# Output product of a hybrid block in float32: classical scheme, or Strassen's with weight sums on VectorE

## What was changed

The 16 row tiles of `merged` and `w_out` are paired (t with t + 8), the 512 positions are cut into two halves of 256 and the 2,048 output columns into halves of 1,024. Each 2x2 block product is made of seven products instead of eight. There are four column groups of 2 x 256 columns and eight row pairs in each, 32 units; a unit has seven products (`ORDER`) of two 128-position tiles, each three matmuls of 128x128 by 128x256, and the seven sums over the eight units of a group are held in seven of the eight banks. The numbers of the products in the code are 1 to 7. The sums of activations (`merged_sums`, `sraw`) are made on GpSimd, the sums of weights (`weight_sums`) on VectorE. VectorE and GpSimd combine the seven banks in `hrow`, into which `x` is loaded directly. In the last group, products 3 and 2 leave the units and run afterwards, for one 128-position tile after the other (`last_row`), with their weights split separately (`last_hi`, `last_lo`). The third branch's operands go to `uh` and `ul` instead of `gh` and `gl`; `merged` is filled in the order of the pairs. The core of the diff:

```diff
+QC = 256
+GROUPS = D // (2 * QC)
+UNITS = GROUPS * KW
+ORDER = (1, 2, 3, 6, 7, 4, 5)
+FIRST = (3, 2, 6, 4, 5, 1, 7)
+SHARED = (1, 6, 7, 4, 5)
+PIECE = {1: 0, 3: 1, 2: 2, 5: 3, 7: 4, 6: 5, 4: 6}
+Y_PART = slice(3, 7)
+
+
...
+    def output_weights(n):
+
+        g, t = divmod(n, KW)
+        if n == 0:
+            sp.wait_ge(k.gb_st0, 8 * KW)
+            sp.wait_ge(k.gb_st1, 8 * KW)
+        if n < 3:
+            sp.wait_ge(k.w_hi, 2 * (B_OUT - 2) + n + 1)
+        wait(sp, k.w_sum, 3 * (n - 2))
+        wait(sp, k.w_lo, x_part(n - 3) if n > 2 else 0)
+        for half in range(2):
+            row = (t + KW * half) * P
+            sp.dma_start(k.wr[:, n % 3, 2 * half:2 * half + 2, :],
+                         k.w_out[row:row + P, :].rearrange("p (h c) -> p h c", h=2)[:, :, g * QC:(g + 1) * QC]).then_inc(k.w_in_half[n % 3], 16)
+
...
+    def merged_sums(i):
+
+        lo, hi, s = k.merged[:, i, :], k.merged[:, KW + i, :], k.sraw
+        if i == 0:
+            pool.wait_ge(k.g_lo, 3 * KW)
+        tt = pool.tensor_tensor
+        tt(s[:, 0, i, :], lo[:, QC:S], hi[:, QC:S], ALU.add).then_inc(k.m_sum, 1)
+        pool.wait_ge(k.m_sum, 4 * i + 1)
+        tt(s[:, 1, i, :], s[:, 0, i, :], lo[:, 0:QC], ALU.subtract).then_inc(k.m_sum, 1)
+        tt(lo[:, QC:S], lo[:, 0:QC], lo[:, QC:S], ALU.subtract).then_inc(k.m_sum, 1)
+        pool.wait_ge(k.m_sum, 4 * i + 2)
+        tt(s[:, 2, i, :], hi[:, 0:QC], s[:, 1, i, :], ALU.subtract).then_inc(k.m_sum, 1)
+
...
+    def add_shared(g, part):
+
+        last = g == GROUPS - 1
+        rows, half, v = ((0, 1, k.gk0), (1, 1, k.t3), (1, 0, k.t3), (0, 0, k.gk1))[part]
+        if part == 0:
+            pool.wait_ge(k.o_p1, g + 1)
+            pool.wait_ge(k.xr_in, 64 * (g + 1))
+        if last:
+            wait(pool, k.o_ev, (0, 7 * g + 3, 7 * g + 4, 7 * g + 5)[part])
+        else:
+            pool.wait_ge(k.o_ev, 7 * g + (1, 5, 6, 7)[part])
+        o = quarter(k, rows, half, g)
+        pool.tensor_tensor(o, o, halves(v[:, 0:S]), ALU.add).then_inc(k.o_add, 1)
...
-    def output(c, kb, half, m):
-        b = B_OUT + 4 * c + kb
-        slot = b % 2
-        pe.wait_ge(k.w_lo, 2 * b + half + 1)
-        for n in (2 * half, 2 * half + 1):
-            t = 4 * kb + n
-            if m == 0 and c == 0:
-                pe.wait_ge(k.m_lo, t + 1)
-            a, w = bass.ts(m, P), bass.ts(n, S)
-            mm = mm3(pe, ps[4 * (c % 2) + m][:, :], k.uh[:, t, a], k.ul[:, t, a],
-                     k.wh[slot][:, w], k.wl[slot][:, w], t == 0, t == KD - 1)
+    def operand(p, t):
+
+        a1, a2 = slice(0, QC), slice(QC, S)
+        if p in (1, 2, 4, 7):
+            tile = t if p in (1, 7) else KW + t
+            a = a1 if p in (1, 2) else a2
+            return k.uh[:, tile, a], k.ul[:, tile, a]
+        s = {5: 0, 6: 1, 3: 2}[p]
+        return k.sxh[:, s, t, :], k.sxl[:, s, t, :]
+
+    def product(n, p, last_x, last_y):
+
+        g, t = divmod(n, KW)
+        r = ORDER.index(p)
+        bank = ps[(7 * g + r) % 8]
+        if p in (1, 2, 3):
+            pe.wait_ge(k.w_lo, x_part(n))
+        else:
+            pe.wait_ge(k.w_lo, y_part(n))
+        if g == 0:
+            pe.wait_ge(k.m_lo, operand_count("low" if p in (1, 7) else "high" if p in (2, 4) else "sums", t))
+        if n == 0:
+            wait(pe, k.mrg, {4: 2 * KD - 2, 5: 2 * KD - 1}.get(p, 2 * KD - 3 if p == 7 else 0))
+        elif t == 0 and r == 0:
+            if g == 1:
+                pe.wait_ge(k.mrg, 2 * KD)
+            wait(pe, k.o_ev, 7 * (g - 1))
+        elif t == 0 and r == 1:
+            pe.wait_ge(k.o_p1, g)
+        elif t == 0:
+            pe.wait_ge(k.o_ev, 7 * (g - 1) + r - 1)
+        order = product_order(n)
+        after_x = t == KW - 1 and p == order[order.index(last_x) + 1]
+        after_unit = t == 0 and r == 0 and g
+        hi, lo = operand(p, t)
+        wh, wl = k.wph[n % 2][:, PIECE[p], :], k.wpl[n % 2][:, PIECE[p], :]
+        for i in range(2):
+            a, o = slice(i * P, (i + 1) * P), bank[:, i * QC:(i + 1) * QC]
+            mm = pe.matmul(o, hi[:, a], wh, start=t == 0 and i == 0, stop=False)
+            if i == 0 and (after_x or after_unit):
+                mm.then_inc(k.w_used, 1)
+            pe.matmul(o, hi[:, a], wl, start=False, stop=False)
+            mm = pe.matmul(o, lo[:, a], wh, start=False, stop=t == KW - 1 and i == 1)
+        if t == KW - 1:
+            mm.then_inc(k.o_ps, 1)
+        elif p in (last_x, last_y):
+            mm.then_inc(k.w_used, 1)
+
+    for n in range(UNITS):
+        order = product_order(n)
+        last_x = [p for p in order if p in (1, 2, 3)][-1]
+        last_y = [p for p in order if p > 3][-1]
+        for p in order:
+            product(n, p, last_x, last_y)
+
+    def last_row(i, t):
+
+        v, bank, a = t // 2, ps[6 + i], slice(i * P, (i + 1) * P)
+        if t % 2 == 0:
+            pe.wait_ge(k.w_lo, last_part(v))
+        if t == 0:
+            pe.wait_ge(k.o_p1, GROUPS - 1)
+            pe.wait_ge(k.o_ev, 7 * (GROUPS - 2) + 1)
+        for half, p in enumerate((3, 2)):
+            hi, lo = operand(p, t)
+            n = 4 * (v % 2) + 2 * (t % 2) + half
+            wh, wl = k.wph[v // 2][:, n, :], k.wpl[v // 2][:, n, :]
+            o = bank[:, half * QC:(half + 1) * QC]
+            mm = pe.matmul(o, hi[:, a], wh, start=t == 0 and half == 0, stop=False)
+            if i == 0 and t == 0 and half == 0:
+                mm.then_inc(k.w_used, 1)
+            pe.matmul(o, hi[:, a], wl, start=False, stop=False)
+            mm = pe.matmul(o, lo[:, a], wh, start=False, stop=t == KW - 1 and half == 1)
         return mm
 
-    for c in range(4):
-        if c == 1:
-            pe.wait_ge(k.mrg, 2 * KD)
-        wait(pe, k.h_s, 4 * (c - 1))
-        for kb in range(4 if c < 3 else 2):
-            for half in range(2):
-                for m in range(NT):
-                    mm = output(c, kb, half, m)
-                    if kb == 3 and half and m < 3:
-                        mm.then_inc(k.o_ps, 1)
-                mm.then_inc(k.w_used, 1)
-
-    for m in range(3):
-        for half in range(2):
-            output(3, 2, half, m)
-    for m in range(3):
-        for half in range(2):
-            mm = output(3, 3, half, m)
+    for i in range(2):
+        for t in range(KW):
+            mm = last_row(i, t)
         mm.then_inc(k.o_ps, 1)
-    for kb in (2, 3):
-        for half in range(2):
-            output(3, kb, half, 3).then_inc(k.w_used, 1)
 
 
...
+    def weights_x(n):
+        act.wait_ge(k.w_in_half[n % 3], 8 * B_OUT + 32 * (n // 3 + 1))
+        if n < 2:
+            act.wait_ge(k.w_used, 2 * (B_OUT - 1 + n))
+        else:
+            act.wait_ge(k.w_used, x_part(n - 2))
+        m = 3 if n < UNITS - KW else 1
+        act.activation(k.wph[n % 2][:, 0:m, :], k.wr[:, n % 3, 1:1 + m, :], ACT.Copy).then_inc(k.w_hi, 1)
+
+    def weights_y(n):
+        act.wait_ge(k.w_sum, 3 * n + 3)
+        if n > 1:
+            act.wait_ge(k.w_used, y_part(n - 2))
+        act.activation(k.wph[n % 2][:, Y_PART, :], k.wyr[n % 2][:, Y_PART, :], ACT.Copy).then_inc(k.w_hi, 1)
+
+    def last_hi(v):
+        n = UNITS + v
+        act.wait_ge(k.w_in_half[n % 3], 8 * B_OUT + 32 * (n // 3 + 1))
+        act.wait_ge(k.w_used, y_part(UNITS - 2 + v // 2))
+        act.activation(k.wph[v // 2][:, 4 * (v % 2):4 * (v % 2) + 4, :], k.wr[:, n % 3, :, :], ACT.Copy).then_inc(k.w_hi, 1)
+
+    def first_product(g):
+        act.wait_ge(k.o_ps, 7 * g + 1)
+        wait(act, k.o_add, 4 * g)
+        act.activation(k.gk0[:, :], ps[7 * g % 8][:, :], ACT.Copy).then_inc(k.o_p1, 1)
+
...
+LATE = ((0, 1), (2, 3), (4,), (5,), (6, 7))
+EARLY = {2: 6, 3: 7}
+SUMS = {5: 6, 6: 7}
...
+    def late_lo(t):
+        dve.wait_ge(k.m_hi, operand_count("low", t))
         tt(k.ul[:, t, :], k.merged[:, t, :], k.uh[:, t, :].bitcast(F32), ALU.subtract).then_inc(k.m_lo, 1)
+
+    def early_lo(t):
+        dve.wait_ge(k.m_hi, operand_count("high", t))
+        tt(k.ul[:, KW + t, :], k.merged[:, KW + t, :], k.uh[:, KW + t, :].bitcast(F32), ALU.subtract).then_inc(k.m_lo, 1)
+
+    def sums_lo(t):
+        dve.wait_ge(k.m_hi, operand_count("sums", t))
+        tt(k.sxl[:, :, t, :], k.sraw[:, :, t, :], k.sxh[:, :, t, :].bitcast(F32), ALU.subtract).then_inc(k.m_lo, 1)
+
+    def weight_sums(n):
+
+        w, y = k.wr[:, n % 3, :, :], k.wyr[n % 2]
+        dve.wait_ge(k.w_in_half[n % 3], 8 * B_OUT + 32 * (n // 3 + 1))
+        if n < 2:
+            dve.wait_ge(k.w_used, 2 * (B_OUT - 1 + n))
+        else:
+            dve.wait_ge(k.w_used, y_part(n - 2))
+        tt(y[:, 3:5, :], w[:, 1:3, :], w[:, 0:1, :].to_broadcast([P, 2, QC]), ALU.subtract).then_inc(k.w_sum, 1)
+        dve.wait_ge(k.w_sum, 3 * n + 1)
+        tt(y[:, 5, :], w[:, 2, :], y[:, 3, :], ALU.add).then_inc(k.w_sum, 1)
+        dve.wait_ge(k.w_sum, 3 * n + 2)
+        tt(y[:, 6, :], y[:, 5, :], w[:, 3, :], ALU.subtract).then_inc(k.w_sum, 1)
+
+    def weights_x(n):
```

(316 more changed lines are left out.)

86 lines of the change are left out of this document (55 added, 31 removed).

## What the kernel has to compute

```python
D_MODEL = 2048; SEQ = 512            # x: [1, 512, 2048] float32
...
merged = gates[:, :, 0] * p_a + gates[:, :, 1] * p_b + gates[:, :, 2] * p_c
h = h + merged @ w_out[l]            # [512, 2048] @ [2048, 2048]
return rmsnorm(h, final_g)
```

## Baseline

| | |
|---|---|
| median of three runs | 2100.74 us |
| the profiled execution | 2100.62 us |
| its span | 2098.9 us |
| TensorE busy | 2068.0 us (99%), 12,124 matmuls |
| weight loads on TensorE | 1691.9 us (81%) |
| VectorE busy | 1267.7 us (60%) |
| ScalarE busy | 805.0 us (38%) |
| GpSimd busy | 745.1 us (36%) |
| chain that ended last | TensorE 91%, VectorE 3%, DMA 2%, ScalarE 2% |
| granted TensorE clock | 0.998 of full |

### One profiled run, no edit

The page is one execution under the profiler, slowest core; times in us unless marked ns, Lnnn a source line. Parts: engine busy times, 40 slices in busy tenths (PEclk is TensorE's granted clock), DMA queues, the critical chain, the costliest instruction groups (busy, mean ns, idle before and its releaser), DMA issues.

```text
span 2098.9 us, 30735 instructions
## 1 busy us (share of the span) xinstructions
PE 2068.0 (99%) x12124; PEld 1691.9 (81%) x12124; DVE 1267.7 (60%) x1779; ACT 805.0 (38%) x1055; POOL 745.1 (36%) x555
## 2 busy tenths in 40 slices
PE   7999999999999999999999999999999999999998
PEld 6798888887787787877878778777778888888886
DVE  6554343449789597895968959676433435454333
ACT  5433232354443544435444353453242222222223
POOL 0000000028576485764857648567201000100000
PEclk9999999999999999999999999999999999999999
DMA  8244343443333433334333343343356565553334
GB/s 257 62 127 130 104 130 90 116 129 95 109 104 104 113 102 107 104 105 113 104 105 105 105 111 104 105 116 102 105 166 206 171 187 151 177 150 111 113 122 149
DMA packets 382913, 260.63 MB, mean 124 GB/s; under 512 B 23769, under 2 KB 351810, under 8 KB 382146
## 3 DMA queue, kind: packets, MB, share of 16 engines
q1 hardware_dynamic: 364146, 203.16, 35.5%
q0 software_dynamic: 11408, 43.00, 6.1%
q10 hardware_dynamic: 7232, 12.72, 1.6%
HBM read 223.17 MB, written 27.28 MB: 119 GB/s over the span
## 4 chain that ended last, share of the span: by engine, by line
PE 91%; DVE 3%; DMA 2%; ACT 2%; issue 1%; POOLq 0%; ACTq 0%; DVEq 0%; SPq 0%
PE bank L456 29%; PE bank L458 28%; PE bank L457 27%; PE bank L1097 1%; DMA raw<-in_w_kv_mem_dram 1%; DVE wl L450 1%; PE bank L991 1%; PE bank L979 1%; DMA yst<-s_out 1%; ACT wh L442 0%; DVE lb L2042 0%; PE bank L1046 0%; PE bank L1035 0%; PE bank L1060 0%; PE bank L1067 0%
## 5 line engine op out<-in xcount | busy, mean ns | idle before, releaser
L456 PE MATMUL bank<-uh,wh 128*128 128x512 f32 x2048 | 825.9, 403 | 3.3 <-DVE wl L450 3.1
L458 PE MATMUL bank<-uh,wl 128*128 128x512 f32 x2048 | 799.2, 390 | 0.0
L457 PE MATMUL bank<-ul,wh 128*128 128x512 f32 x2048 | 799.0, 390 | 0.0
L450 DVE TENSOR_TENSOR wl<-raw,wh 128x1024 fp32r<-128x1024 f32 x352 | 468.5, 1333 | 477.6 <-ACT wh L442 476.1
L442 ACT ACTIVATE wh<-raw 128x1024 fp32r<-128x1024 f32 x352 | 370.5, 1058 | 554.5 <-DMA raw<-in_w_in_dram 184.2
L456 PEld LDWEIGHTS bank<-uh,wh 128*128 128x128 f32 x2048 | 384.7, 188 | 90.8 <-issue 10.2
L458 PEld LDWEIGHTS bank<-uh,wl 128*128 128x128 f32 x2048 | 384.4, 188 | 83.3
L457 PEld LDWEIGHTS bank<-ul,wh 128*128 128x128 f32 x2048 | 385.2, 188 | 74.1 <-issue 1.9
L622 POOL DMA_DIRECT2D gated_c<-ox x8 | 4.4, 544 | 375.3 <-DVE ox L1805 374.6
L663 POOL TENSOR_TENSOR hr<-tcos,gr 128x512 f32<-128x512 f32 x32 | 51.7, 1617 | 199.4 <-DVE gi L2135 199.2
L1449 ACT ACTIVATE gk<-bank 128x512 f32<-128x512 f32 x48 | 28.7, 599 | 190.7 <-PE bank L458 190.6
(11 more groups left out here) (355 smaller groups left out, 2827.0 us busy)
## 6 DMA issues: line engine op xcount, KB each, us to landing
raw<-in_w_in_dram SPq DMA_DIRECT2D x224, 512.0 KB, 3.9
raw<-in_w_kv_mem_dram SPq DMA_DIRECT2D x32, 512.0 KB, 4.0
raw<-in_w_out_dram SPq DMA_DIRECT2D x32, 512.0 KB, 3.6
gates<-gk ACTq DMA_DIRECT2D x48, 256.0 KB, 4.3
gates<-gates POOLq DMA_DIRECT2D x24, 512.0 KB, 4.6
raw<-in_s_w_glu_dram SPq DMA_DIRECT2D x16, 512.0 KB, 4.0
raw<-in_w_br_c_dram SPq DMA_DIRECT2D x16, 512.0 KB, 3.9
raw<-in_w_br_a_dram SPq DMA_DIRECT2D x16, 512.0 KB, 3.9
```

The lines of the kernel that those rows point to most:

```text
L450: dve.tensor_tensor(k.wl[slot][:, c], k.raw[slot][:, c], k.wh[slot][:, c].bitcast(F32), ALU.subtract).then_inc(k.w_lo, 1)
L456: pe.matmul(o, ah, bh, start=start, stop=False)
L457: pe.matmul(o, ah, bl, start=False, stop=False)
L458: return pe.matmul(o, al, bh, start=False, stop=stop)
```

## Timing with the edit

The edit cost 0.61% of the run time.

| | before | after |
|---|---|---|
| median of the runs | 2100.6 us | 2112.45 us |
| ratio, 95% interval | | 1.0061 (1.0049 to 1.0072) |
| span of the profiled execution | 2098.9 us | 2110.3 us |
| last stage: first matmul start | 1916.86 us | 1915.05 us |
| last stage: last matmul start | 2090.8 us | 2100.5 us |

The change makes the kernel slower by 0.6%. The 11.4 us of the span are 11.6 more in the stage (from the first to the last start of its matmuls, 173.9 to 185.5 us), 1.6 more in the tail, and 1.8 less ahead of the stage. In the stage, 1,251 of the 1,343 distances between starts have their full pace, 0.119 us on average; that pace alone would give 159.8 us. Nine stops give 17.5 us, four stretches of some 16 matmuls each at 0.214 us instead of 0.119 give 6.0 us, and many small delays the last 2.2 us.

A forecast was written before the change was run, and what follows sets the result against it. The prediction took TensorE to bound the last stage: 15.8 us saved on matmuls, less about 10.3 us given back through waits for VectorE and a longer tail, nets 5.5 us, so 2095.2 us, between 2089 and 2103.

The forecast's parts named there:

- TensorE's own part: Last stage: 1,344 matmuls of 256 columns at 0.118 us take 158.3 us instead of 174.1, saving 15.8 us gross.
- the sum of what VectorE gives back: Last stage and tail: TensorE's waits for VectorE at group ends and in short units, plus a longer tail, about 10.3 us.
- the first group's 5 us: First column group: VectorE runs behind, TensorE waits about 5 us, mostly in the two units after the first evictions.
- 1 us to spare in a unit: Each unit: VectorE's weight sums, two low parts and hand-overs, about 3.9 us, fit within TensorE's 4.9 us.
- The rival that was named: Last stage: VectorE, lengthened by GpSimd, paces every unit; stage some 182 us, kernel 2109 us; slower by over 0.2%: chance 0.17.

## Afterwards

### Why the prediction was wrong

The forecast was 2095.2 us (2089 to 2103), faster by 5.5 us; measured were 2112.45 us, slower by 11.8.

**TensorE's own part was right to 1.7 us.** The forecast took 0.118 us for a matmul of 256 columns from another product of the same kernel and got 158.3 us for the stage's 1,344, a gross saving of 15.8 us. It called 0.118 "not quite half" of the 0.227 us of 512 columns; it is a little more than half, and its sum rightly goes by 0.118. The undisturbed pace is 0.119 us, 159.8 us in all, and the saving 14.1 us. With VectorE's weight sums and evictions and GpSimd's additions and gains cut down to a few columns, the stage was 161.3 us and the kernel 2086.8 us, 13 us faster than before.

**The step that failed is the sum of what VectorE gives back,** "about 10.3 us": 5 in the first group, 1.5 and 3 at the next two group ends, 0.5 in the last group, 0.3 in the tail. The stage shows, beyond the undisturbed pace: 7.6 us in the first nine units, 4.4 and 4.7 for the next two sets of eight, 9.0 for the rest, and the tail 1.6 us: 27.3 in all. That the first group's 5 us look nearly right is luck: 4.8 us were lost at its second unit, where GpSimd makes its last two sets of sums of `merged`, and not behind the first evictions, where the forecast put most of them and where 4.4 us more went. Three things were missing from the sum.

1. *GpSimd stands in VectorE's way.* The sum took VectorE's operations at the times they have alone, 0.42 us for 256 columns. At the group ends, GpSimd's additions into the result run beside VectorE's weight sums, both of which have all operands in SBUF, and the sums take 1.40 and 1.37 us. In the last group GpSimd's gains do the same. A sum of only 8 columns, put in the same place, took 1.21 us beside GpSimd and 0.17 us without, and GpSimd's own operation took 1.30 us: the cost is a wait for another engine's operation, up to some 1.0 us at every size from 8 to 1,024 columns, and not a slower rate. With GpSimd's additions and gains cut to one column, the three weight sums at a group end were 2.06 us shorter together and TensorE's stop 2.05 us shorter (0.54 instead of 2.59), and the kernel took 2097.69 us, 14.8 less than the full change. The Trainium skill, SBUF — State Buffer, section "Who interferes with whom", states that a VectorE instruction with two SBUF inputs contends with a GpSimd instruction that reads SBUF, that this contention is an exclusive lock, and that a VectorE instruction with at most one SBUF input, outside the 2-port perf modes, does not contend. The traces agree on all three: the added time was a whole wait, and evictions with one operand in PSUM kept 0.68 us beside GpSimd.

2. *VectorE has next to no slack in the first group and in the last.* 3.9 us of VectorE against 4.9 us of TensorE (42 matmuls at 0.118 us are 5.0) looked like 1 us to spare in a unit. In the first group, with the low parts of `merged` besides, VectorE was busy for 9.35 to 9.65 us of every 10. With GpSimd's two last sets of sums of `merged` moved 8 us later, at the same work, the first stop fell from 3.1 to 0.2 us, yet the kernel took 2111.11 us, only 1.3 us less, and of that only 0.1 us in the stage: new stops came where the collision now was, the next group end's stop grew by 0.5 us, and the clock stayed low longer behind it. With VectorE's weight sums cut to 8 columns, some 1.0 us less of VectorE in each unit, it took 2097.97 us. Each of the two cuts, GpSimd's additions and gains or VectorE's weight sums, gains 14.5 to 15 us out of the 25.7 that all cuts together gain; neither VectorE's own work nor GpSimd's collisions make the loss alone. The units of the last group, which the forecast gave 0.5 us, are the tightest: five products instead of seven leave 3.6 us of TensorE to a unit, but all the weight sums stay. Even where GpSimd rests, these units start 3.87 us apart: VectorE's weight sums, its two low parts and its wait of 0.79 us for ScalarE to round the sums follow one another and take that long. With the sums cut to 8 columns, such units start 3.57 us apart. With the last group made like the others, the stage was 6.7 us shorter and the tail 7.6 us longer, 2112.4 us.

3. *A stop costs more than its length.* Behind each of the four stops of 2.6 to 3.1 us the granted clock is 0.50 for 3.4 us, 1.2 GHz instead of 2.4, and 15 or 16 matmuls take 0.214 us each, 1.5 us lost each time. 6.0 us of the 27 are this. Behind the three stops of 0.54 us that were left at the group ends with GpSimd's work cut, it stayed at 1.00, so the 2 us that a collision added to a stop cost 3.6 us.

**The rival that was named** had VectorE set the pace of every unit, with the lengthening by GpSimd as its reason, at 182 us for the stage and 2109 us. Its time was near; its picture was right only for the last group, whose short units it put at 4 us (3.87 measured). All others but those with a stop run at TensorE's pace, 5.0 us, and most of the loss sits in nine stops, where a burst of VectorE's work, the evictions above all, meets GpSimd's sums, additions or gains.

**The main cause of the measured outcome:** taking seven products instead of eight saves TensorE 14.1 us, and VectorE, which must make weight sums in every unit, make seven evictions at each group's end and wait there for GpSimd's operations, gives back 25.7 us in stops and in the low clock behind them. Cutting the added work of VectorE and GpSimd turned 2112.45 us into 2086.8 us with TensorE's work unchanged.

Not tried: GpSimd's additions on another engine or in another order, or the short units without VectorE's wait for ScalarE's rounding. Nor was it measured by itself how much of the tail's added 1.6 us comes from GpSimd; with its work cut the tail was 0.9 us shorter.

### What to carry to other kernels

A scheme that saves matmuls turns them into elementwise work, so cost that work beside everything that runs with it. Where VectorE and GpSimd both work on SBUF tiles, charge each VectorE operation that takes both inputs from SBUF, small ones above all, up to one GpSimd operation of waiting: two chained sums of 256 columns lost 1.9 us here, one operation of 1,024 columns 1.0. And look at the places where several kinds of work meet, not at a unit's average: 3.9 us in 4.9 is no slack when seven evictions and GpSimd's additions come due in one of them.

### What the runs showed of the hardware

- A VectorE sum of 8 columns took 0.17 us, and 1.21 us beside a GpSimd addition of 1.30 us; one of 256 columns 0.42 and 1.40 us.
- The clock fell after some stops and during others. With 2.59 us without matmuls up to 1967.62 us, the granted clock was 1.00 until 1968.7 and 0.50 from there to 1972.1 us, while matmuls followed each other without a gap; 1.5 us were lost. Stops of 3.1 us went both ways: in the changed kernel the 3.4 us at 0.50 began 1.0 us after the restart, and with GpSimd's additions and gains cut 0.3 us after it; with GpSimd's sums moved, and with the last group made like the others, the clock fell 1.2 and 1.1 us before TensorE started again and stayed low for 6.8 us; 2.3 and 2.4 us were lost.
- The only stop, of 1.15 us, in the kernel with all cuts was followed by no low clock. With the weight sums cut, a stop of 1.67 us and one of 1.04 us, whose beginnings lie 2.6 us apart, were followed by 3.4 us at 0.50, with 15 matmuls at 0.214 us.
